# A decoder block on 8 Trainium2 cores: a smaller descriptor scratch, and what the freed SBUF and a new order of groups are used for

## The chip, the cores and the metric

The kernel runs on the 8 cores of one Trainium2 chip. Each core works on 2 of the 16 sequences, with the same weights; the cores exchange nothing. The metric is device time in microseconds of the slowest core, here the median of several executions. Engines are TensorE (PE), VectorE (DVE), ScalarE (ACT), GpSimd (POOL) and SyncE (SP); POOL, SP and ACT issue DMAs.

## The reference

One block of a Griffin/HGRN2 hybrid, width 1024, 2048 tokens a sequence. Cut to what matters:

```python
h = rms_norm(x, norm_g)
xa, ga, q, f, i, gb, gma, gmb = split(h @ w_in)          # 8 x 1024 columns
# branch a: conv of width 4, gated linear recurrence
xa = causal_depthwise_conv(xa, conv_w, conv_b)
ya = rg_lru(xa, rg_wx, rg_bx, rg_wa, rg_ba, lam) * silu(ga)
# branch b: HGRN2, 8 heads of 128, decay f, chunks
q, k = silu(q), (1 - lb) * sigmoid(-f)                   # log decay: log(1 - k)
o = hgrn2_chunked(q, k, i, log_f)                        # S = diag(f) S + k v^T ; o = S^T q
yb = head_rms_norm(o) * silu(gb)
# merge, output projection, residual, final norm
m = sigmoid(gma + b) * (ya @ proj_a) + sigmoid(gmb + b) * (yb @ proj_b)
y = rms_norm(x + m @ w_out, final_norm_g)
```

## The kernel before

**Tiles.** A core has 8 tiles of 512 tokens, four per sequence. A tile's normalised input is HT (128 x 8 x 512, bf16, two copies; `ht_load`, `ht_make`, L543 to L603). Products with a weight go in *groups*: eight 128x512 matmuls into one PSUM bank. `group_fm` (L640) gives 128 features by 512 tokens (xa, q, f, ga, gb, gma, gmb, pa, pb), `group_tm` (L648) 128 tokens by 512 features (i and wo). Four of the eight PSUM banks serve groups, one the small matmuls, three the attention.

**Units.** The 1024 features of a branch are 8 units of 128 (one head each). Per unit m: `xa_group` with the conv on DVE (L675, L677); `bd_unit`, the block-diagonal gates on PE (L688, L691) and their Tanh; `lru_unit`; `q_group` and `f_group`, which evict the bank by Silu (L726) and Tanh (L736) on ACT; `decay_unit`, Ln on ACT (L742), a scan and references on DVE (L743, L744); `decay_exp`, two Exp on ACT, then Q (L762) and K (L763) on DVE; `att_a`, the transpose of K (on PE at L803 if `tile < DT`, else a DMA transpose from ACT's queue at L806) and K times Q (L810); `att_b`, state and output (L828 to L853); `att_c`, the transpose of the head's output (PE L863, or DMA L868). Ln and Exp are in one table of ACT, Silu and Tanh in another, and the order gathers work of one table.

**Weights.** All weights are 88 pieces of 256 KB in bf16 (`PIECES`). POOL loads a piece from f32 in DRAM with a cast (L630, WS<-wpk) into one of 14 WS slots; at a tile given by `STORE`, SP writes it back as bf16 (L633), and from then on SP reloads it (L628, WS<-wbf). `RESIDENT` pieces go into WR buffers (L622) and stay: i0 to i3 and wo0 to wo3. In tile 0 a load is held until the group 14 groups earlier is done.

**Rows of x.** `x_load` (L543) brings 128 rows of x (512 KB) into the ring XR of 3 buffers, for `ht_make` of the next tile and for the residual in `wo_group` (L895), where L920 and L921 finish and store y from the same buffer. `setup` and the line before L984 load constants; FNG (L984) is the final gain.

**Order.** A tile has four phases, c = 4t to 4t + 3; a phase handles two units. Each step is entered by `at(time, ...)` with a time in phases: groups of list S in the first 0.55 of a phase, those of list N in the rest, bd_unit at c + 0.43. Tile t - 1's pa, pb and wo groups run in tile t's phases: pa in phase 0, pb in 1 and 2, wo in 2 and 3. The steps are emitted in the order of these times, and `Prog.arrange` sets each engine's order from them by a list schedule with cost estimates; on the chip each engine then runs its list in order, with semaphore waits. In the first phases of tile 0, q and f hold their banks until ACT reads them:

```python
def q_group(tile, m):
    ps = group_fm("q", m, tile, *hsrc(tile))
...
    act(lambda e: e.activation(Q[:, :], ps.f32, AF.Silu), [ps], [bQ], 490.0, T_SILU)
```

Of the kernel before, what the change touches and what calls it, by code (L numbers as in the profile page):

```python
# [5 lines left out]
F32 = mybir.dt.float32  # L6
# [4 lines left out]
D = 1024  # L11
# [7 lines left out]
LRU_C = 8.0  # L19
HG_SCALE = 128.0 ** -0.5  # L20
NSLOT = 14
RESIDENT = 8
XLAT = 8000.0
DT = 5
GATES0 = (4, 4, 4, 4)
I1_FIRST = 2
LAST_X = [(NTILES - 1, 2), (NTILES - 1, 3)]
RAWQ = []
RAWF = []
FIRST_GATES = [("gma", 0, e) for e in range(8)] + [("gmb", 0, e) for e in range(8)]  # L30
AB = 3000.0
BD0 = 0.43
LOOK = 14
FB = 90000.0
LN_HALF = -0.6931471805599453

# [15 lines left out]
PIECES = [(n, m) for n in FM for m in range(8)] + [(n, e) for n in TM for e in range(8)]  # L52
PIDX = {ne: k for k, ne in enumerate(PIECES)}
NP = len(PIECES)
RESIDENT_PIECES = [PIDX["i", e] for e in range(4)] + [PIDX["wo", e] for e in range(RESIDENT - 4)]
PLAN = (3, 3, 0, 4, 2, 4, 3, 1, 4, 2, 3, 4, 3, 4, 2, 3)
STORE = {k: PLAN[n % len(PLAN)] for n, k in enumerate(k for k in range(NP) if k not in RESIDENT_PIECES)}

# [347 lines left out]

def build_nc():
    nc = bass.Bass("TRN2", target_bir_lowering=False)
    dram = {}  # L410
    dram["x"] = nc.dram_tensor("x", [NB * SEQ, D], F32, kind="ExternalInput").ap()
    dram["xt"] = nc.dram_tensor("xt", [NTILES, 128, NCH, TT], F32, kind="ExternalInput").ap()
    dram["wpk"] = nc.dram_tensor("wpk", [NP, 128, 1024], F32, kind="ExternalInput").ap()
    dram["rg_wx"] = nc.dram_tensor("rg_wx", [128, 8, 128], F32, kind="ExternalInput").ap()
    dram["rg_wa"] = nc.dram_tensor("rg_wa", [128, 8, 128], F32, kind="ExternalInput").ap()
    dram["params"] = nc.dram_tensor("params", [128, NPAR], F32, kind="ExternalInput").ap()
    dram["fng"] = nc.dram_tensor("fng", [128, D], F32, kind="ExternalInput").ap()
    dram["consts"] = nc.dram_tensor("consts", [128, 256], F32, kind="ExternalInput").ap()
    dram["y"] = nc.dram_tensor("y", [NB * SEQ, D], F32, kind="ExternalOutput").ap()
    dram["wbf"] = nc.dram_tensor("wbf", [NP, 128, 1024], BF16, kind="Internal").ap()  # L420
    _build(nc, dram)
    return nc

def _build(nc, dram):
    from contextlib import ExitStack
    with ExitStack() as es:
# [6 lines left out]
        def ring(name, n, shape, dt):  # L434
            return Ring([sb("%s%d" % (name, i), shape, dt) for i in range(n)], name)

        PS = [es.enter_context(nc.psum_tensor("PS%d" % i, [128, 512], F32)) for i in range(8)]
        WS = [sb("WS%d" % i, [128, 1024], BF16) for i in range(NSLOT)]
        WR = [sb("WR%d" % i, [128, 1024], BF16) for i in range(RESIDENT)]
        P = Prog({"d": PS[0:4], "b": PS[4:5], "s": PS[5:8], "w": WS})  # L440
# [4 lines left out]
        FNG = sb("FNG", [128, D], F32)  # L445
# [30 lines left out]
        r_ST = ring("ST", 2, [128, 3, 128], F32)  # L476
        r_SBF = ring("SBF", 2, [128, 4, 128], BF16)
        r_DG = ring("DG", 2, [128, 128], F32)
        r_XR = ring("XR", 3, [128, D], F32)
        r_XA = ring("XA", 2, [128, 3 + TT], F32)  # L480
        r_XC = ring("XC", 4, [128, TT], F32)
        r_XCB = ring("XCB", 2, [128, TT], BF16)
# [10 lines left out]
        b_PAR, b_DP, b_FNG = Buf("PAR"), Buf("DP"), Buf("FNG")  # L493
# [10 lines left out]
        s_c = [sem("ld_c%d" % i) for i in range(5)]  # L504
        s_ws = [[sem("ws%d_%d" % (q, i)) for i in range(NSLOT)] for q in range(3)]
        s_wr = [sem("wr%d" % i) for i in range(RESIDENT)]
        s_xf = [sem("xf%d" % i) for i in range(4)]
# [287 lines left out]
        def att_a(tile, m):  # L795
# [179 lines left out]
        def at(time, fn, *args):  # L975
            ev.append((time, len(ev), fn, args))

        def pair(c):
# [2 lines left out]
        at(-3.5, ht_first)  # L981
        at(-0.31, setup_late)
        at(0.17, setup_consts)
        at(1.2, lambda: P.emit("sp", lambda e: e.dma_start(out=FNG[:, :], in_=dram["fng"]), writes=[b_FNG], dma_sem=s_c[1], cost=450.0, nbytes=1 << 19,  # L984
                                after=[P.chains["dense"]]))
        for t in range(1, NTILES):
            at(4 * t - 2.4, ht_load, t)
# [1 line left out]
        for c in range(-1, 4 * NTILES + 4):  # L989
            t, ph = c // 4, c % 4  # L990
            cur, prev, nxt = pair(c), pair(c - 1), pair(c + 1)
            S, N = [], []
            for a in cur:
                S += [(q_group,) + a, (f_group,) + a]
            final = 4 * NTILES - 1
# [9 lines left out]
                S += [(gm_group, name, tt, 4 * (ph % 2) + e) for e in range(4)]  # L1005
            elif tt == NTILES - 1 and ph == 0:
                S += [(gm_group, name, tt, e) for e in range(8)]
            N += [(xa_group,) + a for a in nxt]
            before, here, after = 0 <= t - 1, 0 <= t < NTILES, t + 1 < NTILES
            if ph == 0 and before:  # L1010
                N += [(pa_group, t - 1, e) for e in range(8)]
# [5 lines left out]
                N += [(pb_group, t - 1, e) for e in range(4)]  # L1017
            early = 0 if t == NTILES - 1 else 4
            if ph == 2 and before:
                N += [(pb_group, t - 1, e) for e in range(4, 8)] + [(wo_group, t - 1, e // 2, e % 2) for e in range(early)]  # L1020
            if ph == 3 and before:
                N = [(wo_group, t - 1, e // 2, e % 2) for e in range(early, 8)] + N
            if ph == 3 and here and after or c == 0:
# [3 lines left out]
            for n, g in enumerate(N):  # L1027
                at(c + 0.55 + 0.45 * n / len(N), *g)
            for n, a in enumerate(cur):
                at(c + BD0 + 0.05 * n, bd_unit, *a)  # L1030
                at(c + 0.56 + 0.02 * n, decay_unit, *a)
                at(c + 0.60 + 0.02 * n, lru_unit, *a)
                at(c + 0.64 + 0.02 * n, decay_exp, *a)
# [80 lines left out]
```

How the kernel before makes its waits and increments, by code:

```python
        def run(e, engobj):  # L355
            waited = {}
            for op in self.ops[e]:
                need = {}
                for d in op.deps:
                    sem, val, _ = d.sig
                    if need.get(id(sem), (None, 0))[1] < val:
                        need[id(sem)] = (sem, val)
                for k, (sem, val) in need.items():
                    if waited.get(k, 0) >= val:
                        continue
                    engobj.wait_ge(sem, val)
                    waited[k] = val
                ins = op.fn(engobj)
                if op.sig is not None:
                    ins.then_inc(op.sig[0], op.sig[2])
            if e == "sp":
                for sem, val in finals.values():
                    engobj.wait_ge(sem, val)
```

## Time and profile before

| what | before |
|---|---|
| median of 3 runs | 1399.94 us (1398.71 to 1399.99) |
| span of the profiled execution, slowest core (core 6) | 1393.5 us |
| spans of the 8 cores | 1389.1 to 1393.5 us |
| what lies around the span, against the median | 6.4 us |
| mean granted TensorE clock, per core | 0.990 to 0.992 |
| TensorE instructions | 7138 |
| weight loads from f32 / reloads from bf16 / stores of bf16 | 305 / 335 / 80 |
| DMA: HBM read and written | 301.91 and 37.75 MB, 244 GB/s over the span |

The span runs from the first to the last instruction of the slowest core; the run's time includes a few microseconds around it. The profile counts an engine as busy while a compute instruction runs on it. A matmul is pipelined: it is shown from its start to its modelled end, so that rows of matmuls overlap, and "idle before" counts from the shown end. The name behind an arrow in brackets is what the engine was last waiting for.

### The profile page before, as it was taken

To read this page: it belongs to the slowest core of one execution; us is meant where nothing else is said; L and a number is where in the kernel's file an instruction comes from. 1 tells how busy PE (TensorE), PEld (TensorE's weight loads), DVE (VectorE), ACT (ScalarE), POOL (GpSimd) and SP (SyncE) were. 2 spreads that over 40 slices of the span, in tenths; PEclk is the share of its full clock that TensorE was granted. 3 is DMA by queue.
4 is the path that set the end of the run, shared out by engine and by line. 5 is a ranking of instruction groups with operands and counts; after the bars stand their busy time and mean duration, and the time that the engine had idled before them with its cause. 6 is when DMAs were issued, how large, how long until landed. Compare 5 with 4: busy or idle time off the path is not lost.

```text
span 1393.5 us, 25712 instructions; the slowest of 8 cores (1389.1 to 1393.5 us)
## 1 busy us (share of the span) xinstructions
PE 1345.7 (97%) x7138; PEld 647.0 (46%) x7138; DVE 1059.1 (76%) x1928; ACT 926.2 (66%) x1649; POOL 411.2 (30%) x761
## 2 busy tenths in 40 slices
PE   6988999999999999999999999999999999999997
PEld 2434454444444444444444444444444444444443
DVE  5767788777878777797767987778887777788555
ACT  4777778766677666777666776666767666577632
POOL 4333344434543333322222331222211212110201
PEclk9999999999999999999999999999999999999999
DMA  9999899999999999997999847796577666665471
GB/s 172 178 197 191 118 134 183 172 207 179 190 203 178 217 179 213 201 212 203 217 223 210 257 139 226 169 247 180 143 208 188 187 192 187 169 185 145 122 218 61
DMA packets 146923, 257.74 MB, mean 185 GB/s; under 512 B 39648, under 2 KB 39776, under 8 KB 145888
## 3 DMA queue, kind: packets, MB, share of 16 engines
q0 software_dynamic: 46368, 89.94, 42.9%
q1 hardware_dynamic: 74304, 159.86, 37.7%
q10 hardware_dynamic: 26112, 6.30, 2.6%
q8 instruction: 62, 1.02, 0.3%
q14 instruction: 77, 0.63, 0.2%
HBM read 301.91 MB, written 37.75 MB: 244 GB/s over the span
## 4 chain that ended last, share of the span: by engine, by line
PE 87%; DMA 5%; ACT 3%; issue 2%; DVE 1%; POOL 1%; ACTq 0%; SPq 0%; POOLq 0%; DVEq 0%
PE PS L640 66%; PE PS L648 14%; DMA WS<-wpk 2%; DMA WR<-wpk 2%; PE PS L845 1%; PE PS L810 1%; PE PS L843 1%; PE PS L828 1%; PE PS L688 1%; PE PS L691 1%; PE PS L803 1%; PE PS L863 1%; ACT BB L742 0%; PE PS L598 0%; DMA XR<-x 0%
## 5 line engine op out<-in xcount | busy, mean ns | idle before, releaser
L640 PE MATMUL PS<-HT,WS 128*128 128x512 bf16 x3584 | 842.8, 381 | 9.7 <-ACT QT L726 4.9
L640 PEld LDWEIGHTS PS<-HT,WS 128*128 128x128 bf16 x3584 | 347.9, 98 | 396.0 <-issue 23.8
L630 POOL DMA_DIRECT2D WS<-wpk x305 | 167.3, 551 | 406.2 <-PE PS L640 264.5
L677 DVE SCALAR_TENSOR_TENSOR XC<-XA,PAR,XC 128x512 f32<-128x512 f32 x192 | 142.0, 742 | 1.6 <-DVE XC L677 0.5
L640 PE MATMUL PS<-SGB,WS 128*128 128x512 bf16 x512 | 114.6, 379 | 0.0
L640 PE MATMUL PS<-SG,WS 128*128 128x512 bf16 x512 | 113.6, 379 | 0.0
L537 POOL TENSOR_SCALAR SMALL<-SMALL 128x4 f32<-128x4 f32 (+1 forms) x101 | 30.1, 298 | 274.6 <-DVE SMALL L850 185.8
L538 POOL TENSOR_TENSOR SMALL<-SMALL,NHALF 128x4 f32<-128x4 f32 (+1 forms) x101 | 103.6, 1026 | 12.3
L833 ACT ACTIVATE SBF<-ST,G 128x128 bf16<-128x128 f32 x192 | 76.2, 397 | 21.5 <-DVE ST L837 16.7
L811 DVE TENSOR_TENSOR ATT<-PS,MSK 128x512 bf16<-128x512 f32 x64 | 43.3, 687 | 60.0 <-PE PS L810 47.2
L743 DVE TENSOR_TENSOR_SCAN BB<-KEEP,BB 128x512 f32<-128x512 bf16 x64 | 77.5, 1215 | 4.4 <-ACT BB L742 4.4
L783 ACT ACTIVATE SGB<-PS 128x512 bf16<-128x512 f32 x64 | 38.1, 596 | 64.1 <-PE PS L640 61.4
L778 ACT ACTIVATE SG<-PS 128x512 bf16<-128x512 f32 x64 | 38.2, 597 | 59.5 <-PE PS L640 57.3
L864 DVE SCALAR_TENSOR_TENSOR SGB<-PS,PAR,SGB 128x512 bf16<-128x512 bf16 x40 | 29.4, 746 | 62.8 <-PE PS L863 60.3
L640 PEld LDWEIGHTS PS<-SGB,WS 128*128 128x128 bf16 x512 | 49.6, 98 | 57.3
L640 PEld LDWEIGHTS PS<-SG,WS 128*128 128x128 bf16 x512 | 49.5, 98 | 56.5
L837 DVE SCALAR_TENSOR_TENSOR ST<-ST,G,PS 128x128 f32<-128x128 f32 x128 | 43.7, 341 | 32.9 <-ACT SBF L833 32.3
L648 PE MATMUL PS<-WR,GB 128*128 128x512 bf16 x256 | 62.8, 379 | 5.5 <-DVE BREF L744 3.5
L689 ACT ACTIVATE GI<-PS,DP 128x512 f32<-128x512 f32 x64 | 44.0, 687 | 32.4 <-PE PS L688 32.1
L788 ACT ACTIVATE GA<-PS,DP 128x512 bf16<-128x512 f32 x64 | 43.7, 684 | 32.0 <-PE PS L640 25.2
L648 PE MATMUL PS<-WS,GB 128*128 128x512 bf16 x256 | 62.4, 379 | 0.0
L709 DVE TENSOR_TENSOR_SCAN MM<-AA,HST,XC 128x512 f32<-128x512 f32 x48 | 61.0, 1275 | 0.9
(136 smaller groups left out, 2261.2 us busy)
## 6 DMA issues: line engine op xcount, KB each, us to landing
WS<-wbf SPq DMA_DIRECT2D x335, 256.0 KB, 4.0
WS<-wpk POOLq DMA_DIRECT2D x305, 256.0 KB, 10.2
XR<-x SPq DMA_DIRECT2D x58, 512.0 KB, 9.3
wbf<-WS SPq DMA_DIRECT2D x80, 256.0 KB, 7.9
y<-XR SPq DMA_DIRECT2D x30, 512.0 KB, 5.7
HT<-xt POOLq DMA_DIRECT2D x7, 1024.0 KB, 12.7
WR<-wpk POOLq DMA_DIRECT2D x8, 256.0 KB, 21.4
GA<-xt SPq DMA_DIRECT2D x2, 512.0 KB, 6.9
```

Source lines behind the costliest of these rows:

```text
L538: pool(lambda e: e.tensor_tensor(SMALL[:, c0:c0 + w], SMALL[:, c0:c0 + w], NHALF[:, 0:w], ALU.pow), [bs, b_NH], [bs], 160.0 + 220.0 * w, b ...
L630: P.emit("pool", lambda e: e.dma_start(out=W.phys[:, :], in_=dram["wpk"][k]), [], [W], dma_sem=s_ws[1], cost=560.0, nbytes=1 << 19, after= ...
L640: P.emit("pe", lambda e, k=k: e.matmul(ps.f32, W.phys[:, k * 128:(k + 1) * 128], src(k), start=(k == 0), stop=(k == 7)), [W] + src_bufs(k) ...
L648: P.emit("pe", lambda e, V=W[k // 2], k=k: e.matmul(ps.f32, src(k), V.phys[:, (k % 2) * 512:(k % 2 + 1) * 512], start=(k == 0), stop=(k == ...
L677: dve(lambda e, k=k: e.scalar_tensor_tensor(C[:, :], X[:, k:k + TT], par(P_CW + 8 * k + m), C[:, :], ALU.mult, ALU.add), [bX, bC, b_PAR], ...
L689: act(lambda e, ps=ps: e.activation(I[:, :], ps.f32, AF.Tanh, bias=dp(72 + m), scale=0.5), [ps, b_DP], [bI], 590.0, T_SILU)
L709: dve(lambda e: e.tensor_tensor_scan(M[:, :], A[:, :], X[:, :], HST[:, m:m + 1], ALU.mult, ALU.add), [bA, bX, b_HST[m]], [bM], 1200.0)
L743: dve(lambda e: e.tensor_tensor_scan(B[:, :], KEEP[:, :], B[:, :], 0.0, ALU.mult, ALU.add), [bB, b_KEEP], [bB], 1130.0)
L788: act(lambda e: e.activation(G[:, m, :], ps.f32, AF.Tanh, bias=dp(c + m), scale=0.5), [ps, b_DP], [bG[m]], 590.0, T_SILU)
L811: dve(lambda e: e.tensor_tensor(T[:, :, :], pa.f32.rearrange("p (h t) -> p h t", h=4), MSK[:, :].unsqueeze(1).to_broadcast([128, 4, 128]), ...
L833: act(lambda e, n=n, cur=cur: e.activation(SB[:, n, :], cur, AF.Copy, scale=G3[:, m, n:n + 1]), [bcur, b_G3[m]], [bSB], 292.0, bias=AB)
L837: dve(lambda e, n=n, cur=cur, dst=dst: e.scalar_tensor_tensor(dst, cur, G3[:, m, n:n + 1], pk.f32[:, CS[n]], ALU.mult, ALU.add), [pk, bcur ...
```

## The change

- `dynamic_dma_scratch_size` is 4096 bytes a partition instead of the default 16384. The 12 KB go to four more WR buffers (2 KB each; wo4 to wo7 stay too, `RESIDENT` 12) and a fourth XR buffer (4 KB).
- `DT` 4: tile 4 transposes K and the heads' outputs by DMA, as tiles 5 to 7 do.
- `RAWQ`, `RAWF`: for units 2 to 7 of tile 0, DVE copies the q and f banks to SBUF and ACT reads them there. (The branches for it are in `q_group` and `f_group` already.)
- Phase 2's xa groups stand behind pb4 to pb7 and ahead of wo (in tile 0 at the end of list N).
- FNG is loaded at 4.2 instead of 1.2, that is in tile 1.
- The last phase's bd_unit is entered at c + 0.3.

```diff
-RESIDENT = 8
+RESIDENT = 12
-DT = 5
+DT = 4
-RAWQ = []
-RAWF = []
+RAWQ = [(0, m) for m in range(2, 8)]
+RAWF = [(0, m) for m in range(2, 8)]
+BD1 = 0.3
+FNG_AT = 4.2
-RESIDENT_PIECES = [PIDX["i", e] for e in range(4)] + [PIDX["wo", e] for e in range(RESIDENT - 4)]
+RESIDENT_PIECES = [PIDX[p] for p in ([("i", e) for e in range(4)] + [("wo", e) for e in range(8)] + [("i", e) for e in range(4, 8)])[:RESIDENT]]
-    nc = bass.Bass("TRN2", target_bir_lowering=False)
+    nc = bass.Bass("TRN2", target_bir_lowering=False, dynamic_dma_scratch_size=4096)
-        r_XR = ring("XR", 3, [128, D], F32)
+        r_XR = ring("XR", 4, [128, D], F32)
-        at(1.2, lambda: P.emit("sp", lambda e: e.dma_start(out=FNG[:, :], in_=dram["fng"]), writes=[b_FNG], dma_sem=s_c[1], cost=450.0, nbytes=1 << 19,
+        at(FNG_AT, lambda: P.emit("sp", lambda e: e.dma_start(out=FNG[:, :], in_=dram["fng"]), writes=[b_FNG], dma_sem=s_c[1], cost=450.0, nbytes=1 << 19,
-            N += [(xa_group,) + a for a in nxt]
+            X = [(xa_group,) + a for a in nxt]
+            N += X if ph != 2 else []
-                N += [(pb_group, t - 1, e) for e in range(4, 8)] + [(wo_group, t - 1, e // 2, e % 2) for e in range(early)]
+                N += [(pb_group, t - 1, e) for e in range(4, 8)] + X + [(wo_group, t - 1, e // 2, e % 2) for e in range(early)]
+            elif ph == 2:
+                N += X
-                at(c + BD0 + 0.05 * n, bd_unit, *a)
+                at(c + (BD1 if c == final else BD0) + 0.05 * n, bd_unit, *a)
```

How this moves instructions shows at four places. (New lines stand 2 to 5 lines lower, so L640 is L642 in the changed kernel.) First TensorE in tile 0, around the second pair of heads. L640 are dense groups, L863 transposes the first pair's outputs, L803 transposes a K, L810 is K times Q. Before:

```order
L691 MATMUL PS<-XCB,WAb 128x512
L648 MATMUL PS<-WS,HT 128x512 x3
L640 MATMUL PS<-HT,WS 128x512 x32
L863 MATMUL PS<-IDB,ONB 128x128 x8
L803 MATMUL PS<-IDB,KT 128x128 x4
L810 MATMUL PS<-QT,KT 128x128 x4
L803 MATMUL PS<-IDB,KT 128x128 x4
L810 MATMUL PS<-QT,KT 128x128 x4
L828 MATMUL PS<-VV,KTT 128x128 x4
L640 MATMUL PS<-HT,WS 128x512 x29
```

And in the changed kernel:

```order
L650 MATMUL PS<-WS,HT 128x512 x15
L642 MATMUL PS<-HT,WS 128x512 x46
L865 MATMUL PS<-IDB,ONB 128x128 x4
L642 MATMUL PS<-HT,WS 128x512 x4
L865 MATMUL PS<-IDB,ONB 128x128 x4
L642 MATMUL PS<-HT,WS 128x512
L805 MATMUL PS<-IDB,KT 128x128 x3
L642 MATMUL PS<-HT,WS 128x512
L805 MATMUL PS<-IDB,KT 128x128
L812 MATMUL PS<-QT,KT 128x128 x3
L642 MATMUL PS<-HT,WS 128x512
L812 MATMUL PS<-QT,KT 128x128
L642 MATMUL PS<-HT,WS 128x512 x11
L805 MATMUL PS<-IDB,KT 128x128 x4
```

The first K is wanted 66 dense matmuls after the gate matmul with WAb (35 before), and 13 more stand between the two K's, where none stood.

Second, TensorE at the first tile's output groups (L648 with WR,GB), which need GB from the last pb group (L640 with SGB). Before:

```order
L640 MATMUL PS<-SGB,WS 128x512 x4
L648 MATMUL PS<-WR,GB 128x512 x8
L648 MATMUL PS<-WS,GB 128x512 x8
L648 MATMUL PS<-WR,GB 128x512 x8
L648 MATMUL PS<-WS,GB 128x512 x8
L640 MATMUL PS<-HT,WS 128x512 x80
```

And in the changed kernel:

```order
L642 MATMUL PS<-SGB,WS 128x512 x2
L642 MATMUL PS<-HT,WS 128x512 x16
L847 MATMUL PS<-SBF,QT 128x128
L845 MATMUL PS<-VV,ATT 128x128
L847 MATMUL PS<-SBF,QT 128x128
L845 MATMUL PS<-VV,ATT 128x128
L847 MATMUL PS<-SBF,QT 128x128
L845 MATMUL PS<-VV,ATT 128x128
L847 MATMUL PS<-SBF,QT 128x128
L650 MATMUL PS<-WR,GB 128x512 x32
L642 MATMUL PS<-HT,WS 128x512 x80
```

Two xa groups (L642, HT, x16) now stand between pb and wo, and all of wo's pieces are in WR.

Third, SP's queue in tile 0, with the stores of bf16 pieces, FNG and the rows of x. Before:

```order
L633 DMA wbf<-WS 128x1024 x2
L984 DMA FNG<-fng 128x1024
L543 DMA XR<-x 128x1024 x3
L633 DMA wbf<-WS 128x1024
L543 DMA XR<-x 128x1024 x4
L633 DMA wbf<-WS 128x1024
L628 DMA WS<-wbf 128x1024 x2
```

And in the changed kernel:

```order
L635 DMA wbf<-WS 128x1024 x2
L545 DMA XR<-x 128x1024 x4
L635 DMA wbf<-WS 128x1024
L545 DMA XR<-x 128x1024 x4
L635 DMA wbf<-WS 128x1024
L630 DMA WS<-wbf 128x1024
L986 DMA FNG<-fng 128x1024
```

FNG is behind the rows of x, and eight rows of x go out where seven did.

Fourth, TensorE in tile 7's last phases. The changed kernel, from the last gma groups on (L690 and L693 are the gate matmuls of the bd units):

```order
L642 MATMUL PS<-HT,WS 128x512 x48
L690 MATMUL PS<-XCB,WXb 128x512
L812 MATMUL PS<-QT,KT 128x128 x4
L642 MATMUL PS<-HT,WS 128x512 x64
L693 MATMUL PS<-XCB,WAb 128x512
L642 MATMUL PS<-HT,WS 128x512 x4
L812 MATMUL PS<-QT,KT 128x128 x2
L642 MATMUL PS<-HT,WS 128x512
L812 MATMUL PS<-QT,KT 128x128 x2
```

Between the rows that want the two K's of a pair (L812) stand 68 dense matmuls.

## Rows read from the trace of the kernel before

**Rows 1.** Page, part 1: busy time, share of span, instructions.

```profile
PE 1345.7 (97%) x7138; PEld 647.0 (46%) x7138; DVE 1059.1 (76%) x1928; ACT 926.2 (66%) x1649; POOL 411.2 (30%) x761
```

**Rows 2.** Stretches, core 6: length, engines' busy time (instructions), TensorE's clock, DMA, GB/s.

```profile
87.30:100.00 12.70, 6.39 (x39) 3.62 (x38) 8.51 (x14) 12.34 (x25) 1.42 (x4) 0.73 1.05 198
93.30:100.00 6.70, 5.17 (x22) 2.73 (x23) 2.62 (x6) 6.67 (x15) 0.18 (x1) 0.50 1.03 186
134.30:141.00 6.70, 5.80 (x14) 2.11 (x15) 5.69 (x10) 3.30 (x7) 0.56 (x2) 0.50 1.08 152
1325.50:1332.30 6.80, 5.68 (x17) 2.33 (x18) 5.28 (x9) 4.38 (x6) 0.74 (x2) 0.50 1.14 343
```

**Rows 3.** Timeline of TensorE, 84 to 100: start, length, instruction [idle before].

```profile
87.31 0.61 PE L863 MATMUL PS<-IDB,ONB 128*128 128x128 bf16 x8
92.09 0.38 PE L803 MATMUL PS<-IDB,KT 128*128 128x128 bf16 x4 [4.17 <-DVE KT L763]
...
94.83 0.59 PE L803 MATMUL PS<-IDB,KT 128*128 128x128 bf16 x4 [2.14 <-DVE KT L763]
```

**Rows 4.** Timeline of TensorE, 129 to 146.

```profile
128.75 1.89 PE L640 MATMUL PS<-HT,WS 128*128 128x512 bf16 x8
...
132.87 0.38 PE L803 MATMUL PS<-IDB,KT 128*128 128x128 bf16 x4 [2.01 <-DVE KT L763]
...
135.20 9.06 PE L640 MATMUL PS<-HT,WS 128*128 128x512 bf16 x28 [1.73 <-ACT QT L726]
```

**Rows 5.** The wo groups: by line, whole span; then TensorE's timeline, 608 to 613.

```profile
L648 PE MATMUL PS<-WR,GB 128*128 128x512 bf16 x256 | 62.8, 379 | 5.5 <-DVE BREF L744 3.5 <-DVE GB L881 2.0
...
612.12 0.38 PE L648 MATMUL PS<-WR,GB 128*128 128x512 bf16 x1 [1.85 <-DVE BREF L744]
```

**Rows 6.** Timeline of TensorE, 1278 to 1334.

```profile
1282.26 2.10 PE L640 MATMUL PS<-HT,WS 128*128 128x512 bf16 x9 [2.07 <-ACT QT L726]
...
1324.24 0.38 PE L810 MATMUL PS<-QT,KT 128*128 128x128 bf16 x4 [1.96 <-DVE KT L763]
1326.62 3.57 PE L640 MATMUL PS<-HT,WS 128*128 128x512 bf16 x8 [1.99 <-DVE XR L895]
```

**Rows 7.** Timeline of TensorE, 107 to 114.

```profile
112.72 0.59 PE L640 MATMUL PS<-HT,WS 128*128 128x512 bf16 x2 [1.24 <-DMA WS<-wpk]
```

**Rows 8.** DMA, 8 to 132: queues with share of 16 engines; issues with median landing.

```profile
q0 software_dynamic: 8833, 16.89, 89.0%
q1 hardware_dynamic: 2177, 6.45, 16.6%
...
WS<-wpk POOLq DMA_DIRECT2D x62, 256.0 KB, 18.3
```

**Rows 9.** The lines L774 and L806: duration in ns min/median/max.

```profile
L774 DVE CAST VV<-PS x64: 659/680/692, 44.9 to 1232.2; 128x512 bf16<-128x512 f32 x64
...
L806 ACTq DMA_TRANSPOSE KTT<-KT x24: 1204/1207/2645, 867.6 to 1327.2; - x24
```

**Rows 10.** Timeline of POOL, 8 to 20 and 100 to 108.

```profile
8.34 2.91 POOL L630 DMA_DIRECT2D WS<-wpk  x5 [6.44 <-DMA GA<-xt]
...
12.24 3.76 POOL L630 DMA_DIRECT2D WS<-wpk  x7
...
106.16 0.53 POOL L630 DMA_DIRECT2D WS<-wpk  x1 [1.64 <-PE PS L640]
```

**Rows 11.** DMA issued by POOL at 106.1 to 106.2: us to landing.

```profile
WS<-wpk POOLq DMA_DIRECT2D x1, 256.0 KB, 18.7
```

**Rows 12.** Timeline of SP's queue, 55 to 112 and 1313 to 1330.

```profile
93.49 16.58 SPq L543 DMA_DIRECT2D XR<-x  x4
...
1318.49 0.38 SPq L543 DMA_DIRECT2D XR<-x  x1
```

**Rows 13.** DMA issued by POOL at 8.3 to 8.4: us to landing.

```profile
WS<-wpk POOLq DMA_DIRECT2D x1, 256.0 KB, 6.0
```

**Rows 14.** DMA issued by POOL at 148.0 to 148.1: us to landing.

```profile
WS<-wpk POOLq DMA_DIRECT2D x1, 256.0 KB, 4.3
```

## Prediction

> **What bounds the kernel now.** I read the busy table first: TensorE is busy 97% of the 1393.5 us span and VectorE, the next, 76% [rows 1]. So only TensorE's idle stretches and its slow ones can be won, and its work itself. The table by stretches shows where it is slow: in three stretches of about 6.7 us its granted clock is 0.50 of full (1.2 instead of 2.4 GHz), and in each the rows just before or inside show it waiting [rows 2]. The timeline of TensorE then names the waits. They sit in four places:
>
> - Tile 0, second pair of heads: 4.17 and 2.14 us idle, both for K (VectorE L763) [rows 3]. The clock falls with the second. At half clock the 5.17 us of busy time from 93.3 to 100 [rows 2] take twice what they need, so 2.6 us more: 8.9 us.
> - Tile 0, third pair: 2.01 us for K and 1.73 us for Q's Silu (ACT L726) [rows 4], and half of 5.80 us at the low clock [rows 2]: 6.6 us.
> - Output groups of tiles 0 to 5: the first wo group waits for the sums in GB. The row by line has 5.5 us of it [rows 5], six gaps, one per tile; the one shown is 1.85 us. A gap hides about 0.16 us more, as a 512-column matmul is shown 0.38 us long [rows 5] but the next starts after (1.89 - 0.38)/7 = 0.216 [rows 4]. So 6.5 us.
> - Tile 7: 2.07 us for Q's Silu at 1282; then 1.96 us for K and 1.99 us for an XR row at 1324 to 1327 [rows 6], and half of 5.68 us at the low clock [rows 2]: 6.8 us for the latter place.
>
> Besides these there is one DMA wait of 1.24 us at 112.7, for a weight piece [rows 7]. It matters more than its size: from 8 to 132 us the POOL queue alone fills 89% of the DMA engines and the rest come to over 100%, and the 62 weight loads land a median of 18.3 us after issue [rows 8].
>
> **The change, part by part.**
>
> *Raw q and f in tile 0.* VectorE copies six q and six f banks out, and the Silu and Tanh follow from SBUF. So the banks no longer wait for ACT to finish its Ln/Exp stretch, and ga and gb groups, which need banks, come ahead of the attention rows that wait for K. A copy of this form costs 0.68 us (the copy of i, L774) [rows 9]: 12 x 0.68 = 8.2 us of VectorE, hidden, since it works 8.51 of the 12.7 us in the first of these stretches [rows 2]; if that cover goes they lie on K's chain, 4 x 0.68 = 2.7 us per pair of units at most.
>
> Second pair of heads: counted from the last gate (WAb) matmul ahead, TensorE now has 66 dense matmuls instead of 35 before the first row that wants K, 31 x 0.216 = 6.7 us against 4.17 us of idle time, and 13 instead of none between the two K's, 2.8 us against 2.14. So the 8.9 us of waiting goes. But what is late next is the weights. TensorE then wants everything after 100 us some 9 us earlier, while the engines are already full. The last f piece of tile 0, issued at 106.16, lands 18.7 us later, at 124.9 [rows 10, 11], and TensorE starts its group at 128.75 [rows 4]: 3.9 us of room. So at most 3.9 us can be kept here unless bytes go away. Two moves of bytes: FNG (512 KB) goes behind this stretch, about 1.8 us of the engines (89% of 124 us over 62 weight loads, each with 512 KB at its source; a little less, as other loads share it) [rows 8], and with a fourth XR buffer the fourth row of x of tile 2 comes into it, another 1.8 us; before, four x loads already trickled out in 16.58 us as buffers came free [rows 12]. They cancel. I take 3.0 us; bounds 0 (x rows bunched ahead of the weights) and 10.1 (8.9 and the 1.24, weights landing with the earlier demand).
>
> Third pair: same reason, 6.6 us of waiting; its pieces are issued before it and the pieces behind it land well ahead, so the gain stands unless the copies delay K. I take 6.0, between 0 and 6.6.
>
> *xa groups between pb and wo.* Two xa groups, 16 x 0.216 = 3.5 us, stand between the last pb group and wo. All six together wait 5.5 us, and the one shown, 1.85 us, is far below 3.5, so they are covered: 6.5 us. Bounds 5 (a wait that is longer than its gap shows) and 6.5. What it delays is the conv of these units, a phase before bd wants them: nothing.
>
> *DMA transposes from tile 4.* 64 transposes of 128 columns leave TensorE. From [rows 3], the second row: 8 of them in 0.61 us, the last shown 0.22, so (0.61 - 0.22)/7 = 0.056 us each: 3.6 us. They become 16 DMA transposes on ACT's queue, 1.2 us each to issue [rows 9], 19 us in a tile of 1393.5/8 = 174 us. Tiles 5 to 7 do this already, and TensorE shows no wait for it. Eight ACT copies go too. Bounds 2 and 3.6.
>
> *Four more pieces kept.* 28 reloads and 4 stores fewer on SP's queue, from tile 1 on; no wait of TensorE there is for such a load, so zero. The queue has room there without it.
>
> *4 KB descriptor scratch.* The trace shows nothing of this resource. What it shows is how many POOL loads stood in flight: five from 8.34, then seven from 12.24 at 0.54 us each, of which four had gone out when the first landed, 6.0 us after issue [rows 10, 13], so at least nine with 16 KB. A quarter of that is two. Upper bound of the harm, two at a time, is the slower rival below; lower bound none. I take none. 
> *Tail: bd earlier, order of xa, fourth XR buffer.* At 1318.49 an x row is asked for, only as a buffer comes free [rows 12], and 7 us later TensorE waits for L895, which adds onto such a row [rows 6]. With four buffers the row is there. And 68 dense matmuls (14.7 us) now stand between the rows that want the two K's, where 8 stood [rows 6]; the xa groups and the bd matmuls come earlier too, so ACT's chain to K starts earlier and has cover. I take 6.2 of 6.8 us; bounds 0 and 6.8. Of the 2.07 us at 1282, where a q group follows xa groups, I take 0.6, bounds 0 and 2.07 (ACT still has the Exp chain ahead of that Silu).
>
> Sum: 3.0 + 6.0 + 6.5 + 3.6 + 6.2 + 0.6 = 25.9 us. The profiled span of 1393.5 us would be 1367.6; 6.4 us lie around it against the median of the runs shown, 1399.94, and stay. **1374 us.** The bounds taken all low give 7 us of gain (1393), all high 6.5 + 10.1 + 6.6 + 3.6 + 6.8 + 2.1 = 35.7 (1364).
>
> **The rivals.**
>
> *A, the weights keep up.* DMA in tile 0 is not the next bound, since issues move up with the groups and the other stretches of the queue take them: 7.1 us more, **1367**. For it: only one wait of 1.24 us in the trace. Against: engines full, landing after 18 us, 3.9 us of room.
>
> *B, K stays late elsewhere.* The third pair and the tail lose their named waits but others come (ACT in its Ln/Exp stretch, VectorE with the copies, Q or K one group later), and with them the low clock. Left are 6.5 + 3.6 + 3.0: **1387**. For it: both places wait on the end of one long chain over ACT and VectorE, and VectorE gets more to do. Against: the order puts 6 us and more of dense work ahead of it.
>
> *C, slower: the small ring throttles POOL.* If 4 KB holds two loads and POOL waits until they have landed, each pair costs one unhidden landing in tile 0. An unloaded load takes 4.3 us [rows 14], of which 1.8 are the engines': 2.5 us per pair, 31 pairs of the 62 loads [rows 8], 78 us, less 25.9: **1452**. It decides from 25.9/31 = 0.84 us per pair. For it: nine in flight were needed before. Against: nine is only what was seen, not what fits; from tile 1 on it would matter less.
>
> *D, nothing nets.* What is won is waited for again in tile 0 and the tail, and wo and transposes come back as DMA waits: 1400.
>
> **How the numbers follow.** Forecast 0.56, A 0.14, B 0.24, C 0.04, D 0.02. The range 1364 to 1389 takes in the forecast's own bounds that are likely (1366 to 1382), A, and B with 2 us; it leaves out C, D and some of B. A measurement of this kernel tells 0.2% (2.8 us) from no change; faster comes from the forecast, A and B: 0.94, the same from D: 0.02, slower from C: 0.04.
>
> **What would show it.** Right: no low-clock stretch at 93 to 100, 134 to 141 and 1325 to 1332; no idle time ahead of wo in tiles 0 to 5; in their place one or more waits of L642 for a wpk load, some 6 us in total between 95 and 120 us; 64 instructions on TensorE fewer than the 7,138 [rows 1]. For A: no such wait. For B: waits for K (L765) or QT (L728) with a clock of 0.50 behind them. For C: POOL's loads go out in pairs and TensorE waits for them all through tile 0. Wrong, in any case, if tiles 1 to 6 have new gaps, above all for reloads in tile 4, whose transposes share the engines with them.

## The result, and the profile after

| | before | changed |
|---|---|---|
| median of 5 runs | 1399.44 us | 1390.42 us |
| ratio to before | 1 | 0.9938 (95%: 0.992 to 0.9956) |
| span of the profiled execution, slowest core | 1393.5 us | 1389.4 us (core 0) |

Faster by 8.7 us by the ratio (9.0 by the medians), where 25.9 were forecast: outside the range. To see where the rest went I summed, for each stretch, the time by which matmuls started later than they could (0.216 us after a 512-column one, 0.056 after one of 128, 0.11 within the f32 ones of `ht_make`). This table is worked out from all of TensorE's rows, as the mean over the six cores whose records are complete; "three moves" is the best kernel of the runs below. The bounds are fixed times, so a wait near one can count on its other side in a kernel that runs ahead.

| TensorE time lost, us | before | changed | three moves |
|---|---|---|---|
| start to 60 | 10.2 | 11.8 | 10.9 |
| 60 to 126 (tile 0, second pair) | 11.0 | 15.8 | 3.0 |
| 126 to 160 (third pair) | 6.0 | 2.7 | 2.2 |
| 160 to 260 (tile 1) | 0.9 | 0.5 | 2.7 |
| 260 to 285 (first wo groups) | 1.2 | 1.7 | 3.5 |
| 285 to 680 (wo of tiles 1 and 2) | 5.5 | 1.9 | 1.6 |
| 680 to 830 (tile 4) | 1.1 | 3.0 (1.8 to 5.5) | 0.8 |
| 890 to 950 (tile 5) | 1.1 | 5.3 | 0.0 |
| 1050 to 1120 (tile 6) | 1.3 | 4.9 | 0.1 |
| 1260 to 1310 (tile 7) | 3.1 | 1.3 | 1.5 |
| 1310 to the last matmul | 6.7 | 1.3 | 0.7 |
| last matmul's start to the end | 10.7 | 8.4 | 8.4 |

With 3.6 us of transposes gone from tile 4, the changed kernel has won where I said in the third pair, at wo and in tile 7, and lost in tile 0's second pair and in tiles 4 to 6.

The column of the changed kernel is one execution, and it drew a long one: its eight cores span 1386.8 us in the mean, those of the four other executions 1381.1 to 1383.4. Two of the runs below (tile 4's transposes back on TensorE, the fourth x row held) have the same order of instructions on every engine up to 680 us. They lose 13.4 and 13.0 in the second pair instead of 15.8, and 16.4 and 16.0 from 60 to 285 us instead of 20.7; the kernel before loses 19.1 there. So the second pair lost more than before in any case, but by 2.0 to 4.8 us, and some 4 us in this column belong to the execution and not to the program.

Behind its first line, which is the start of the program, the list of TensorE's waits in the changed kernel (whole span, core 0: waiting line, what it waited for, us in total, times, longest) says on what the time was lost:

```profile
PE PS L600 <- DVE DG L599: 8.0, 3, 4.6
PE PS L642 <- DMA WS<-wpk: 6.8, 1, 6.8
PE PS L642 <- DMA WS<-wbf: 2.2, 1, 2.2
PE PS L847 <- ACT SBF L835: 1.9, 1, 1.9
PE PS L650 <- DMA WR<-wpk: 1.7, 2, 1.0
PE PS L642 <- DVE HT L585: 1.4, 5, 0.3
PE PS L805 <- DVE KT L765: 1.4, 1, 1.4
```

The waits of [rows 3, 5, 6] for K and GB are gone but for 1.4 us; new ones stand in their place. **Tile 0.** TensorE's timeline, 84 to 118:

```profile
97.69 0.28 PE L845 MATMUL PS<-VV,ATT 128*128 128x128 bf16 x2
104.76 1.44 PE L642 MATMUL PS<-HT,WS 128*128 128x512 bf16 x3 [6.79 <-DMA WS<-wpk]
...
110.88 0.22 PE L847 MATMUL PS<-SBF,QT 128*128 128x128 bf16 x1 [1.89 <-ACT SBF L835]
```

TensorE reaches the gmb1 group at 98.0, finds no weights, and then falls to the low clock: in the table by stretches (columns as in [rows 2])

```profile
100.00:118.00 18.00, 10.56 (x41) 5.70 (x42) 6.89 (x16) 5.12 (x12) 5.46 (x10) 0.64 1.05 239
```

the granted clock is 0.64 from 100 to 118; [rows 2] had 0.73 from 87.3 to 100, where it is 1.00 now. POOL's timeline, 75 to 79, and the landing of the piece issued at 77.85 show what stood ahead of it:

```profile
76.12 0.53 POOL L551 DMA_DIRECT2D HT<-xt  x1
...
77.85 0.54 POOL L632 DMA_DIRECT2D WS<-wpk  x1 [0.92 <-PE PS L650]
```

```profile
WS<-wpk POOLq DMA_DIRECT2D x1, 256.0 KB, 26.8
```

The 1 MB load of tile 1's HT goes out just before gmb1, which lands 26.8 us after issue, at 104.6. Over the eight cores TensorE waits there for 4.7 to 9.4 us.

The kernel before has the same piece at the same place. POOL's timeline, 75 to 79, the landing of the piece, and TensorE's timeline, 100 to 114:

```profile
77.21 0.54 POOL L630 DMA_DIRECT2D WS<-wpk  x1 [0.19 <-PE PS L648]
```

```profile
WS<-wpk POOLq DMA_DIRECT2D x1, 256.0 KB, 29.1
```

```profile
105.56 3.19 PE L640 MATMUL PS<-HT,WS 128*128 128x512 bf16 x14
```

It landed at 106.3, and the gmb1 group, the ninth of these matmuls, started at 105.56 + 8 x 0.216 = 107.3: 1.0 us of room.

**Tiles 5 and 6.** L600 is the small f32 matmul of `ht_make`; it wants the diagonal matrices DG that VectorE makes (L599). VectorE's timeline, 915 to 931, with TensorE's row behind it:

```profile
927.61 0.75 DVE L872 SCALAR_TENSOR_TENSOR SGB<-ONT,PAR,SGB 128x512 bf16<-128x512 bf16 x1 [6.79 <-DMA ONT<-ONB]
928.28 0.48 DVE L599 TENSOR_SCALAR DG<-IDF,SMALL 128x128 f32<-128x128 f32 x2
928.71 0.46 PE L600 MATMUL PS<-DG,ONF 128*128 128x128 f32 x2 [2.68 <-DVE DG L599]
```

VectorE stands for 6.79 us at the product with a head's transposed output, and DG is queued behind it. Whole span, the line of that transpose (landing in us min/median/max; who waited, us, times):

```profile
L870 ACTq DMA_TRANSPOSE ONT<-ONB x32: 1203/1220/2709, 730.0 to 1347.2; - x32
...
  DVE SGB L872: 22.0, 6
...
DMA to landing us min/median/max: 2.4/5.2/17.4
```

In the kernel before VectorE waited there for 0.6 us in all. Why the transpose is late shows in ACT's timeline of the changed kernel in tile 6:

```profile
1072.55 1.05 ACT L595 ACTIVATE JNK<-XR 128x1024 bf16<-128x1024 f32 x1
...
1078.92 1.37 ACTq L808 DMA_TRANSPOSE KTT<-KT  x1
...
1081.70 1.60 ACTq L808 DMA_TRANSPOSE KTT<-KT  x1
1083.39 1.90 ACTq L870 DMA_TRANSPOSE ONT<-ONB  x1
```

and of the kernel before at the same place:

```profile
1069.09 1.04 ACT L593 ACTIVATE JNK<-XR 128x1024 bf16<-128x1024 f32 x1
1069.43 1.49 ACTq L868 DMA_TRANSPOSE ONT<-ONB  x1
...
1078.50 1.06 ACT L593 ACTIVATE JNK<-XR 128x1024 bf16<-128x1024 f32 x1
1079.71 2.89 ACTq L806 DMA_TRANSPOSE KTT<-KT  x2
```

Before, ONT went out at 1069.4, ahead of the fourth square of x (1078.5) and of the K transposes. Now the fourth square stands at 1072.55 and ONT goes out behind both K transposes.

### The profile page after: what moved, and what is told of

Same layout as the page of the kernel before. It is cut to its first block, busy times and chain, and to the rows that moved or that the text cites. A ratio compares the mean times of both kernels' runs of the same rounds, so it can differ in the third digit from the quotient of the medians.

```text
span 1389.4 us, 25496 instructions; the slowest of 8 cores (1384.1 to 1389.4 us)
## 1 busy us (share of the span) xinstructions
PE 1342.8 (97%) x7074; PEld 644.7 (46%) x7074; DVE 1060.0 (76%) x1940; ACT 914.8 (66%) x1641; POOL 426.9 (31%) x749
## 4 chain that ended last, share of the span: by engine, by line
PE 83%; DMA 9%; DVE 3%; issue 2%; ACT 1%; POOL 1%; ACTq 1%; SPq 0%; DVEq 0%; POOLq 0%
PE PS L642 63%; PE PS L650 14%; DMA WS<-wpk 3%; DMA WR<-wpk 2%; DMA ONT<-ONB 2%; DMA WS<-wbf 1%; PE PS L847 1%; PE PS L812 1%; PE PS L845 1%; PE PS L830 1%; PE PS L693 1%; PE PS L690 1%; DMA GB<-xt 1%; PE PS L600 1%; PE PS L805 0%
## 5 line engine op out<-in xcount | busy, mean ns | idle before, releaser
L642 PE MATMUL PS<-HT,WS 128*128 128x512 bf16 x3584 | 836.1, 382 | 13.0 <-DMA WS<-wpk 6.8
L642 PEld LDWEIGHTS PS<-HT,WS 128*128 128x128 bf16 x3584 | 348.6, 98 | 406.0 <-issue 25.9
L632 POOL DMA_DIRECT2D WS<-wpk x289 | 158.6, 552 | 390.2 <-PE PS L642 237.0
L650 PE MATMUL PS<-WR,GB 128*128 128x512 bf16 x512 | 117.2, 379 | 1.7 <-DMA WR<-wpk 1.7
L642 PE MATMUL PS<-SGB,WS 128*128 128x512 bf16 x512 | 117.5, 379 | 0.8 <-DVE SGB L872 0.8
L642 PE MATMUL PS<-SG,WS 128*128 128x512 bf16 x512 | 113.6, 379 | 0.0
L539 POOL TENSOR_SCALAR SMALL<-SMALL 128x4 f32<-128x4 f32 (+1 forms) x101 | 35.8, 355 | 230.8 <-DVE SMALL L852 163.9
L642 PEld LDWEIGHTS PS<-SGB,WS 128*128 128x128 bf16 x512 | 49.3, 98 | 58.1 <-issue 1.2
L642 PEld LDWEIGHTS PS<-SG,WS 128*128 128x128 bf16 x512 | 49.5, 98 | 56.4
L650 PEld LDWEIGHTS PS<-WR,GB 128*128 128x128 bf16 x512 | 48.7, 98 | 58.1 <-issue 3.0
L676 POOL COPY HALO<-XA 128x3 f32<-128x3 f32 x48 | 16.7, 350 | 164.7 <-ACT XA L674 164.4
L695 DVE SCALAR_TENSOR_TENSOR XC<-GI,XC 128x512 f32<-128x512 f32 x64 | 44.1, 689 | 26.0 <-ACT GI L691 25.8
L790 ACT ACTIVATE GB<-PS,DP 128x512 bf16<-128x512 f32 x64 | 43.7, 687 | 28.5 <-PE PS L642 25.4
```

Source lines behind the costliest of these rows:

```text
L632: P.emit("pool", lambda e: e.dma_start(out=W.phys[:, :], in_=dram["wpk"][k]), [], [W], dma_sem=s_ws[1], cost=560.0, nbytes=1 << 19, after= ...
L642: P.emit("pe", lambda e, k=k: e.matmul(ps.f32, W.phys[:, k * 128:(k + 1) * 128], src(k), start=(k == 0), stop=(k == 7)), [W] + src_bufs(k) ...
L650: P.emit("pe", lambda e, V=W[k // 2], k=k: e.matmul(ps.f32, src(k), V.phys[:, (k % 2) * 512:(k % 2 + 1) * 512], start=(k == 0), stop=(k == ...
L695: dve(lambda e: e.scalar_tensor_tensor(X[:, :], I[:, :], 1.0, X[:, :], ALU.add, ALU.mult), [bX, bI], [bX], 615.0)
L790: act(lambda e: e.activation(G[:, m, :], ps.f32, AF.Tanh, bias=dp(c + m), scale=0.5), [ps, b_DP], [bG[m]], 590.0, T_SILU)
```

## The experiments

Three theories stood against each other. *Order*: the fourth XR buffer moved ACT's order in tiles 5 and 6. *Weights*: tile 0 is bound by the bytes ahead of the gmb pieces. *Contention or ring*: the engines are just fuller with 16 more transposes, or the 4 KB scratch slows POOL's loads. All ratios are to the kernel before on the same chip; the changed kernel's is 0.9938. The experiments ran on three chips, and the changed kernel was not run again beside them, so a difference from it is one of ratios. "Lost" is TensorE time as in the table.

**Three XR buffers.**

```diff
-        r_XR = ring("XR", 4, [128, D], F32)
+        r_XR = ring("XR", 3, [128, D], F32)
```

> The changed kernel with three XR buffers instead of four, nothing else. Order theory: the fourth buffer lets ACT square a fourth row early; that shifted ACT's order, so that the DMA transpose of a head's output in tiles 5 and 6 is issued 14 us later, behind two transposes of K, lands in the busy stretch, and VectorE waits for it with the small diagonal matrices of the next tile's normalisation queued behind. With three buffers the waits ahead of L600 in tiles 5 and 6 go (3 to 5 us each, up to 8 us a core together), and up to 2 us of the XR wait in tile 7 come back: 1384 us, 6 below the changed kernel. Contention theory (the DMA engines carry 16 more transposes and are simply fuller): the order of ACT does not matter, the waits of tiles 5 and 6 stay, 1390 us or more.

Measured: 0.9949 (0.9934 to 0.9964), no gain where 6 us were expected. But tiles 5 and 6 lose 0.1 us each on every core with complete records instead of 5.3 and 4.9, and VectorE's wait for ONT (core 7) is

```profile
  DVE SGB L872: 3.4, 2
```

so the order theory holds there. Tile 7 loses 6.8 from 1260 on (2.6 with four), but not by the wait for an XR row: on none of the eight cores TensorE waits for XR. The planner set other orders from tile 0 on with three buffers, and the waits here are for Q's Silu, Q and the gates. And tile 4 loses 0.3 us on some cores and up to 15.9 on others, which hides the gain: the spans run from 1370.4 to 1390.6. The table by stretches of the slowest core, 5 (last columns: clock, DMA share, GB/s):

```profile
715.00:723.00 8.00, 7.09 (x45) 3.72 (x45) 4.71 (x10) 5.23 (x11) 3.11 (x6) 1.00 1.06 251
724.00:735.00 11.00, 11.00 (x53) 4.99 (x52) 10.98 (x23) 9.38 (x16) 3.87 (x9) 1.00 1.31 71
```

For 11 us its DMA engines were full and moved 71 GB/s, and TensorE then waits 8.3 us for a bf16 reload. What held the engines is not settled.

**Tile 4's transposes back on TensorE.**

```diff
-DT = 4
+DT = 5
```

> The changed kernel with tile 4's transposes back on TensorE (DT 5). In tile 4 POOL still loads from f32 and the transposes land 15 to 17 us after issue, where the median of tiles 5 to 7 was 3.4 us. Both theories: TensorE gets 3.6 us of transposes back, and the 1.8 to 5.5 us of waits in tile 4 shrink to under 1. Order theory: tiles 5 and 6 are as in the changed kernel, 1390 us within 2. Contention theory: tiles 5 and 6 lose their waits too, 1383 us.

Measured: 0.9938 (0.9923 to 0.9953), as the order theory had it. Tile 4 loses 0.4 us on every core; tiles 5 and 6 still 3.9 and 4.1, by the same wait (core 2):

```profile
PE PS L600 <- DVE DG L599: 7.3, 3, 3.7
```

So the transposes of tile 4 are what makes tile 4 lose, and not what makes tiles 5 and 6 lose.

**Tile 2's x rows late.**

```diff
-            after = [P.chains["dense"]] if tile == 1 else ()
+            after = [P.chains["dense"]] if tile < 3 else ()
```

> The changed kernel with the four x rows of tile 2 held until the dense group ahead of their place (they are fetched in tile 0 now and used some 100 us later); 2 MB leave the full stretch of tile 0. Weights theory (what bounds tile 0 are the bytes ahead of the gmb pieces): the wait of 6.8 us at 98 us shrinks by the part of those rows that goes out before 104 us, 2 to 4 us, and the time by 3 to 5: 1386 us. Ring theory (the 4 KB scratch lets fewer POOL loads stand in flight, and these are late for that): the rows are on another queue, the wait stays within 1 us, 1390 us.

Measured: 0.9935 (0.9922 to 0.9948). The second pair loses 12.8 instead of 15.8, which looks like the 3 us that were expected. But the two runs that have the changed kernel's order there and did not move these rows lose 13.4 and 13.0; TensorE's wait for wpk is 4.1 us in the mean of the cores here, 4.9 and 4.1 there. So no gain from these rows alone is shown in the second pair. The first wo groups lose 6.2 (1.7 in the changed kernel, 0.0 in those two runs), with waits for the first loads of the wo pieces, beside which the x rows now go out (timeline of TensorE, core 5):

```profile
267.41 0.59 PE L650 MATMUL PS<-WR,GB 128*128 128x512 bf16 x2 [1.11 <-DMA WR<-wpk]
```

The weights theory is not decided by this run; the move cost some 6 us at its new place.

**The scratch alone, in the kernel before.**

```diff
-    nc = bass.Bass("TRN2", target_bir_lowering=False)
+    nc = bass.Bass("TRN2", target_bir_lowering=False, dynamic_dma_scratch_size=4096)
```

> The kernel before with the 4 KB scratch and nothing else; every instruction is in the same place. My theory: the ring still holds all loads that stand in flight, so the span is that of before within 1 us. What lies outside the span was 6.4 us with before and 1.5 with the changed kernel: if the scratch is what shortens that, the time falls by 4 to 5 us to 1395; if not, 1399. Ring theory: tile 0 loses some us at its weight loads, 1403 us or more.

Measured: 0.9986 (0.9977 to 0.9995), 2 us faster. Tile 0 loses what it lost before (10.2 in the second pair), so the ring theory falls, and rival C with it: POOL issues the same five and then seven loads at the same pace as in [rows 10], and the first lands 6.6 us after issue, so that at least nine stand in flight with 4 KB too. The 2 us stand at the end: from the last matmul's start to the end of the span 8.4 to 8.9 us on all eight cores, where it was 10.7 on all eight.

**The fourth x row held from tile 5 on** (four buffers kept).

```diff
-                T, b, i = x_load(tile, j, after)
+                T, b, i = x_load(tile, j, [P.chains["dense"]] if j == 3 and tile > 4 else after)
```

> The changed kernel, four XR buffers kept, but from tile 5 on the fourth x row of the normalisation is asked for only at its place in the program, so that ACT's order in tiles 5 and 6 has the transpose of the head's output ahead of the K transposes again (as with three buffers). Order theory: the waits ahead of L600 in tiles 5 and 6 (2 to 7 us each) fall under 1, and tile 7 keeps its gain, so some 7 us less than the changed kernel: ratio to before 0.989. If it is the fourth buffer's extra transfer itself that fills the engines there, the waits stay: ratio 0.994.

Measured: 0.9877 (0.9859 to 0.9895). Tiles 5 and 6 lose 0.2 each, tile 7 keeps its gain (1.5 and 1.0). With the buffer there and the order changed back, the waits go, as with three buffers: it was the order. (The held row's transfer moves with it; that part is not separated.) Tile 4 loses more, 5.5 to 11.1.

**Tile 0's bytes.** MARK is the dense group that stands at phase 4.0.

```diff
-            after = [P.chains["dense"]] if tile == 1 else ()
+            after = [P.chains["dense"]] if tile == 1 else MARK if tile == 2 else ()
+        MARK = []
+        at(4.0, lambda: MARK.append(P.chains["dense"]))
-            at(4 * t - 2.4, ht_load, t)
+            at(4 * t - (2.4 if t > 1 else 2.1), ht_load, t)
```

> The changed kernel with two transfers moved out of tile 0's full stretch: the x rows of tile 2 held to about 150 us, and the 1 MB HT load of tile 1 behind the last gmb pieces (it stands just ahead of the gmb1 piece that TensorE waits 6.8 us for). Weights theory: the wait of 6.8 us at 98 us goes, the ones behind it (1.9 for the state copy, the low clock after it) shrink, and tile 0's losses from 60 to 126 us fall from 15.8 to 6 us: ratio 0.987; at worst HT itself comes late at 150 us and takes back 3. Rival (the wait is only moved: the same bytes are wanted before 150 us, so the wait comes back at the next piece or at HT): within 2 us of the changed kernel, 0.994.

Measured: 0.9855 (0.9842 to 0.9869). The second pair loses 3.4 instead of 15.8 (13.0 to 13.4 in the two runs with the changed kernel's order), tile 1 3.0 instead of 0.5 and the first wo groups 2.9 instead of 1.7. On no core TensorE waits for wpk there. Table by stretches, the same place as above:

```profile
100.00:118.00 18.00, 16.60 (x91) 8.14 (x92) 13.19 (x28) 12.98 (x25) 10.80 (x20) 1.00 1.09 167
```

The clock is full and TensorE has 91 instructions where it had 41. The weights theory holds. Since the x rows alone showed no gain, the load of HT is the likely one of the two; it was not moved alone.

**No raw copies.**

```diff
-RAWQ = [(0, m) for m in range(2, 8)]
-RAWF = [(0, m) for m in range(2, 8)]
+RAWQ = []
+RAWF = []
```

> The changed kernel without the raw copies of q and f in tile 0. Both waits for K in tile 0 come back: from 60 to 126 us the losses are those of before, 11, instead of 15.8, and from 126 to 160 us 6 instead of 2.7. Weights theory: since the second pair's gain was given back to the weights, the copies are worth only the third pair's 3 us minus 5 lost ahead of it, and without them the time is 1 to 2 us less: ratio 0.993. If the copies are a gain as I forecast (9 us), it is 1.000.

Measured: 0.99 (0.9883 to 0.9918), below the changed kernel, so the gain of 9 us that I forecast for the copies is not there. By the ratios they even *cost* some 5 us, but the table doesn't show that: the second pair loses 13.1 without them and the third 3.4, and from 60 to 285 us it is 16.9, against 16.0 and 16.4 in the two runs that have the copies and the changed kernel's order there. So in tile 0 the copies are worth under 1 us in this kernel. Tile 4 loses 1.5 instead of 3.0.

**Both moves** (the edits of the fourth row and of tile 0's bytes).

> The moves of the two runs before together: x rows of tile 2 and HT of tile 1 later, and the fourth x row held from tile 5 on. The gains lie in different tiles, so they should add: 10 + 7 us below the changed kernel, ratio 0.982. Where they don't, one of them is another wait's cover.

Measured: 0.9846 (0.9832 to 0.9859). They don't add: tiles 0, 5 and 6 have both gains, but tile 4 loses 6.8 (2.2 to 11.1) where the second alone had 0.6. The timelines of ACT, 715 to 752, and of TensorE, 735 to 752 (core 3), show why:

```profile
738.77 1.06 ACT L595 ACTIVATE JNK<-XR 128x1024 bf16<-128x1024 f32 x1 [8.97 <-DMA XR<-x]
```

```profile
741.98 10.23 PE L642 MATMUL PS<-HT,WS 128*128 128x512 bf16 x38 [8.12 <-ACT QT L728]
```

ACT stands for 8.97 us at the square of the held row, which comes late in tile 4; Q's Silu is behind it, and TensorE waits 8.12 us for that.

**Three moves:** the fourth row held only from tile 6 on.

```diff
-                T, b, i = x_load(tile, j, [P.chains["dense"]] if j == 3 and tile > 4 else after)
+                T, b, i = x_load(tile, j, [P.chains["dense"]] if j == 3 and tile > 5 else after)
```

> As the run of both moves, but with the fourth x row held only from tile 6 on, that is in the normalisations done during tiles 5 and 6. In the run of both, tile 4 lost 2 to 11 us where the run with tile 0's moves alone lost 0.2 to 1.6 there; the only difference in tile 4 is the fourth row held for tile 5's normalisation. Order theory: tile 4 loses 0.2 to 1.6 us again, tiles 5 and 6 stay at 0.2: ratio 0.980. If tile 4's loss is chance of that run (weight reloads late behind the transposes, whatever the order), 2 to 11 us stay: 0.9846.

Measured: 0.9816 (0.9801 to 0.9831), 1371.15 us, spans 1361.9 to 1368.6. Tile 4 loses 0.8 (0.2 to 2.4), tiles 5 and 6 nothing: with the row of tile 4 asked for early again, its wait is gone. It beats both kernels; by its ratio it is 25.7 us under the kernel before. What is left of waits (core 6):

```profile
PE PS L865 <- DVE ONB L855: 3.3, 2, 2.5
PE PS L650 <- DMA WR<-wpk: 2.2, 2, 1.5
PE PS L642 <- ACT QT L728: 2.1, 2, 1.6
```

**Three moves with tile 4 on TensorE** (DT 5).

> The run of three moves with tile 4's transposes on TensorE. They cost 3.6 us there. If tile 4 already loses under 1.6 us, this is 2 to 3.5 us slower than the run of three moves (0.982); if it loses 5 or more on the slowest core, this is faster by that less 3.6 (0.982 against 0.9846).

Measured: 0.982 (0.9805 to 0.9835), the same within its interval. Tile 4 loses 0.4 and pays 3.6 of transposes: moving them to DMA is worth 3 us of span on the mean core, 1 on the slowest.

**Three moves without raw copies.**

> The run of three moves without the raw copies. Now that the weights are there, the copies should earn what I forecast for them: without them K is waited for again in tile 0, 6 to 9 us in the second pair and 4 to 6 in the third, ratio 0.988 to 0.990. If the copies are worth nothing even with the weights there, it is as the run of three moves.

Measured: 0.9828 (0.9813 to 0.9843), a miss: only 1.2 thousandths, inside the intervals. K is waited for again,

```profile
PE PS L805 <- DVE KT L765: 5.1, 2, 2.9
```

and the two pairs lose 8.5 and 5.1 instead of 3.0 and 2.2, as forecast for the copies. But tile 1 and the first wo groups lose 0.5 and 1.3 instead of 2.7 and 3.5. What the copies win early, half of it is waited for again behind.

**Three moves with 8 pieces kept.**

```diff
-RESIDENT = 12
+RESIDENT = 8
```

> The run of three moves with 8 pieces kept instead of 12. I had priced the four more kept pieces at zero. If they save a wait, it is one for reloads in tiles 4 to 6, where SP's queue has 28 loads more: up to 5 us. If they cost, it is in tile 0's first wo groups, where TensorE waits for the late first loads into WR (2 to 3 us): then this run is 1 to 2 us faster there. I expect within 2 us of the run of three moves: 0.980.

Measured: 0.989 (0.9876 to 0.9905), 10 us slower, a miss. Tile 4 loses 7.3 instead of 0.8, the stretch after 1310 4.3 instead of 0.7. One of the waits in tile 4 (core 5):

```profile
755.38 0.27 PE L830 MATMUL PS<-VV,KTT 128*128 128x128 bf16 x1 [3.32 <-DMA KTT<-KT]
```

A transpose lands too late there. The expectation's 28 reloads are wrong: over the whole program this run has 16 reloads and 4 stores more on SP's queue (335 and 80 against 319 and 76) and 12 loads more on POOL's (313 against 301). The planner also set another order, on TensorE from 257 us on and on ACT in tile 4. So the four kept pieces are worth 10 us here; how much of it is their traffic and how much the order is not separated.

## Why the prediction was wrong

By its terms, with what the table measured:

- *Tile 0, second pair: 3.0 forecast, -4.8 measured* (-2.0 and -2.4 in the two runs with the same order there). This is the step that failed first. The mechanism was named (late next are the weights), and its sign came: 6.8 us of waiting for wpk, where some 6 were expected. Two things were priced wrong. I counted the room at the last f piece (3.9 us) and not at the piece that comes first: gmb1, behind the 1 MB of HT, had 1.0 us. An engine that runs in order and has waited 6.8 us there can't use the room behind it. And I priced the wait as if nothing came with it: of the 15.5 us lost on core 0, 6.8 are the weights, 1.9 the wait for SBF behind them, and most of the rest the low clock (0.64 from 100 to 118). So the bound below of 0 was wrong too. The runs with the bytes moved show the 8 us to be there.
- *Third pair: 6.0 forecast, 3.3 measured*, right in kind. Of the 2.7 us that are left, 1.4 are a wait for K.
- *wo: 6.5 forecast*, right for the waits on GB. From 285 to 680, where two of the six stood, 3.6 us are gone; the three in tiles 4 to 6 are gone as well, but new ones stand there. At the first wo groups 0.5 were lost on waits for first loads into WR; that price was missing, but it is 0.0 in the two runs with the same order.
- *Transposes: 3.6 forecast.* TensorE got them, but tile 4 lost 1.9 more than before, although its wo wait went. "Tiles 5 to 7 do it without a wait" was no evidence for tile 4, where POOL still loads f32 weights and SP stores bf16: the first two of ONT land after 15 to 17 us there, and TensorE's own longest wait is for a reload (2.2). I had listed tile 4 as the place to look if I was wrong, and gave it no price. (The row with eight transposes is the first of [rows 3], not the second.)
- *Kept pieces: zero forecast, 10 us measured* in the kernel of three moves (6.5 of TensorE time in tile 4, 3.6 after 1310). The traffic saved was also misread: 16 reloads and 4 stores on SP's queue and 12 loads on POOL's, not 28 reloads. I priced two edits one at a time that share the DMA engines; the trace of before had neither the transposes in tile 4 nor such a wait. That the pieces are worth nothing without the transposes is not shown: no run has 8 pieces and the other edits with tile 4 on TensorE.
- *Scratch: zero forecast, 2 us gained*, at the end of the program. The ring holds at least the nine loads that stood in flight with 4 KB as well. The 61 weight loads of the run with the scratch alone land a median of 19.4 us after issue in 8 to 132 us, 59 of the changed kernel 17.5, 62 before 18.3.
- *Tile 7: 6.8 forecast, 7.2 measured* (9.8 to 2.6), right in sum, and in part by luck. With three buffers 4.2 of it are lost again, but what comes back are waits for Q and its Silu, and not the wait for the XR row: the fourth buffer is not what removed that one.
- *Not in the sum at all: 7.8 us lost in tiles 5 and 6.* This term was put at nothing without a reason: I took the fourth XR buffer as a resource only. The order of every engine is made by a list schedule, and one more free buffer moved a square on ACT, and by that a transpose behind two others. I had compared the order on TensorE and SP, and on ACT and VectorE not in these tiles.
- *Around the span: 6.4 us, taken as fixed.* This was no property of the kernel: it set the median of three executions against the span of another. In every execution with both numbers on record the time is 1.5 to 2.1 us above the longest span, 37 of the kernel before among them. So the profiled execution of before took some 1395 us, less than any of the five whose median the table gives (1397.9 to 1400). With 1.5 in its place the forecast would have been 1369. The two profiled executions differ by 4.1 us, and that is what the table of lost time explains; why the medians differ by 9.0 it can't say.

Rival A's sign (no wait for wpk) did not come. B's time of 1387 is near, but K's waits are gone, so its mechanism is not what happened. C fell by the scratch alone. D (what is won is waited for again) describes tile 0 and tiles 4 to 6 of the changed kernel, but not the third pair, the wo groups and tile 7.

The three moves give 0.9816, and the forecast was 1374/1399.94 = 0.9815. That they are so near is in part luck: by the table the second pair won 8.0 where 3.0 were forecast and the end 2.3 where nothing was, while wo, with what tile 1 and the first wo groups lose, won 2.4 where 6.5 were. It does show that most of the gains were to be had, and that the changed kernel gave them back mainly to two waits that each hang on a few transfers (gmb1's weights, and ONT).

## What to carry to other kernels

When a stall on the critical engine is removed, list the landing of every transfer that it wants next, in its order, and take the smallest room, not a later one: an in-order engine stops at the first. Where a planner sets the order, compare it on all engines and in all tiles after any edit, a larger ring too, and look for DMAs that stand behind something new on the queue that issues them. Edits that use the same DMA engines are priced together. And before a few us of a stretch are put down to a change, see whether a second execution with the same order loses them too.

## What the runs showed of the hardware

- A 128x512 bf16 DMA transpose landed 2.4 us after issue at the least and 17.4 at the most (L870 in the changed kernel, core 0; the latest was issued at 730.0, in tile 4).
- With the 16 KB scratch, 2.4 us passed from the landing of the last y store to the end of the span, with 4 KB 0.3 (core 6 of before, core 0 of the run with the scratch alone; 1.9 to 2.6 and 0.3 over the eight cores). What the program does in this time no row shows.
- In one execution (three XR buffers, 724 to 735 us) the DMA engines of cores 5 and 4 were full and moved 71 and 77 GB/s, while those of core 7, with the same program, were full and moved 213; core 7 lost 0.3 us in tile 4.
